# Norms applied where blocks leave PSUM, and piece-fed first blocks, in a two-layer transformer kernel

## The chip, the cores and the metric

One core of a Trainium2 chip runs the whole kernel in one launch. The metric is the device time of a launch in microseconds, lower is better: 4187.71 us before, the median of 3 runs (4187.01 to 4188.30).

## What is computed

Two blocks over 512 tokens of width 1024, in float32. The parts that the change touches are the feed-forward layers, the norms between sublayers and the conditioning of the second block:

```python
def first_block(...):
    h = x
    h = h + 0.5 * rmsnorm(swiglu(rmsnorm(h, ffn1_pre_w[l]), ffn1_w_gu[l], ffn1_w_down[l]), ffn1_post_w[l])
    u = rmsnorm(h, mix_pre_w[l])
    y = token_mixing(u, mem, w_in[l], ...)
    h = h + rmsnorm(y, mix_post_w[l])
    h = h + 0.5 * rmsnorm(swiglu(rmsnorm(h, ffn2_pre_w[l]), ffn2_w_gu[l], ffn2_w_down[l]), ffn2_post_w[l])

def rmsnorm(x, w):
    y = xf * lax.rsqrt(jnp.mean(xf * xf, axis=-1, keepdims=True) + EPS)
    return (y * w.astype(jnp.float32)).astype(x.dtype)
def swiglu(x, w_gu, w_down):
    g, u = jnp.split(x @ w_gu, 2, axis=-1)
    return (jax.nn.silu(g) * u) @ w_down
```

The second block takes shift, scale and gain vectors from `silu(cond) @ w_ada + b_ada` (two condition rows, 6 x 1024 columns), then runs a long convolution, a neighbourhood attention, a merge `x + g1 * (merged @ w_out)`, and a layer of 16384 experts.

## The kernel before

Features lie on the partitions: a tensor of 512 tokens is DC = 8 pieces of 128 x 512. Weights stream in units of eight 128 x 128 tiles. SyncE's queue loads a unit into a ring of RING = 4 slots, once GpSimd is done with the slot's last unit; ScalarE's `split` copies it to the rounded type (weights_hi, line 1015); GpSimd's `low` makes the rest (weights_lo, line 444); TensorE's `block_` runs three matmuls for each tile (lines 485 to 487: hi x hi, hi x lo of the operand, lo x hi) into one of four banks. So ScalarE splits unit n + 3 while TensorE uses unit n, and needs unit n - 1 to be used first. An operand has a high part (ScalarE) and a low part (VectorE subtracts: `low`, line 1556), made piece by piece.

The order of units is that of the list `PARTS`, and each engine's program is written out by hand in the order of the stages, with counting semaphores between them: pe_steps (tiles used), block_free (banks given back), square_ready and square_used (the two buffers of squares), operand_ready (pieces).

A norm runs so: ScalarE squares each piece (line 1076), TensorE sums over partitions with a matrix of ones in full float32 (`sums`, line 522, two matmul passes each, into bank 4), VectorE takes the mean (line 1542), ScalarE the root (line 1083), VectorE the reciprocal (line 1545); then `normed` multiplies each piece by gain and reciprocal (line 1572), ScalarE makes the high part (line 1090) and VectorE the low part.

At the launch SyncE loads vectors, constants, x (8 pieces) and then the units. TensorE sums the squares of x, runs four units of the conditioning matrix (`ada_unit`, lines 604 and 605, a stationary operand of four columns), and then `ffn("ffn1")`: a loop of 11 turns, each of two pairs of a gate and an up block, with an ada unit behind each block and an `ada_fold` (line 617) after the first. ScalarE takes silu of the gate bank (line 1129), VectorE multiplies it with the up bank (line 1597), which hands both banks back, and splits the product (lines 1600 and 1602); at the end of a turn it copies the ada rows (line 1623). Eight down blocks of 22 tiles follow, copied out by VectorE (line 1533).

After FFN1: eight sums of the branch, root, reciprocal; `post` scales each piece and adds it to the residual (lines 1582 and 1584); eight sums of the residual, root, reciprocal; `normed`; then the 16 blocks of the mix (hg_q, hg_f, hg_i, hg_og). The same two norms stand between wout1 (the last product of the mix, 8 blocks) and FFN2. After FFN2 ScalarE issues seven DMAs (lines 1332 to 1334) and then squares the branch; eight context blocks follow on TensorE. After wout2, whose blocks are added to the residual as they come out (line 2003), there is one norm.

```python
sums(DC, ONES, TOK)
sums(DC, ONES, TOK)
ready = pieces_of(DC)
for m in range(16):
    block_(DC, *x_ops(), ready=ready if m == 0 else None)
```

## Time and profile before

| | before |
|---|---|
| median of 3 runs | 4187.71 us |
| span of the profiled execution | 4185.5 us |
| around the span (median less span) | 2.2 us |
| TensorE busy | 3917.9 us, 94% |
| VectorE, ScalarE, GpSimd busy | 2118.2, 1313.0, 1605.8 us |
| mean granted TensorE clock | 0.970 |

The profile is of one execution. Its page gives the busy time of each engine, the span in 40 slices, the chain that ended last and the costliest groups of instructions. The other views used are the list of waits (which instruction waited for whom, in total, how often, and the longest), the timeline of a stretch (start, duration, engine, line, operation and tiles, and in brackets the idle time before and who ended it; equal instructions in a row are merged, with their count), the instructions of a line or a tile (min, median and max duration), and the busy time in given stretches with the granted clock. PEld is TensorE's weight load. A matmul's duration of 0.39 us overlaps the next one; starts are 0.227 us apart at full clock.

### The profile page before, as it was taken

The numbers are of one execution on the slowest core, as the hardware profiler recorded it, in microseconds if no ns is written. First come the engines' busy times: TensorE is split into PE (matmuls) and PEld (weight loads), VectorE is DVE, ScalarE is ACT, GpSimd is POOL, SyncE is SP. The second block draws the span as 40 slices with busy tenths as digits, with TensorE's granted clock in tenths as the row PEclk, the third lists the DMA queues.
The fourth block names the chain that finished last, engine by engine and source line by source line (L and its number), as shares of the span: only waits on it lengthen the run. The fifth ranks groups of instructions, "written<-read, shape, count | busy, mean of one in ns | idle before, by whom it ended". The sixth has DMA issues, their size and how long they took to land.

```text
span 4185.5 us, 51410 instructions
## 1 busy us (share of the span) xinstructions
PE 3917.9 (94%) x17790; PEld 3107.6 (74%) x17790; DVE 2118.2 (51%) x3673; ACT 1313.0 (31%) x1684; POOL 1605.8 (38%) x653
## 2 busy tenths in 40 slices
PE   7999897999998999689899999999999999999999
PEld 5777576777876887357766768777888888878887
DVE  3331335222244321567556534999994444357775
ACT  4332232233433222232324432335552222221211
POOL 6774242322442444223331134342224444444453
PEclk9999998999999999799999999999999999999999
DMA  5553232222342332212331223344555333435553
GB/s 165 159 157 105 64 95 66 83 77 85 117 150 65 96 100 91 62 48 78 91 90 62 93 85 114 118 126 151 192 186 169 115 115 103 143 125 183 204 175 130
DMA packets 201102, 484.94 MB, mean 116 GB/s; under 512 B 14184, under 2 KB 80680, under 8 KB 196298
## 3 DMA queue, kind: packets, MB, share of 16 engines
q1 hardware_dynamic: 176096, 430.82, 33.0%
q10 hardware_dynamic: 24874, 52.32, 3.5%
q8 instruction: 88, 1.44, 0.1%
q14 instruction: 44, 0.36, 0.0%
HBM read 418.07 MB, written 65.01 MB: 115 GB/s over the span
## 4 chain that ended last, share of the span: by engine, by line
PE 39%; DVE 9%; issue 1%; DVEq 1%; DMA 1%; ACT 0%; POOL 0%; SPq 0%; ACTq 0%; POOLq 0%
PE bank L485 11%; PE bank L486 11%; PE bank L487 11%; PE bank L937 2%; PE bank L673 1%; PE bank L638 1%; DVE matches L2061 1%; PE bank L545 1%; DVE reciprocal_root L1545 1%; DVE one_hot_j L2074 1%; DVE one_hot_i L2073 1%; DVE matches L2058 0%; PE bank L911 0%; DVE expert_ijg L2062 0%; DVE top_index L2032 0%
## 5 line engine op out<-in xcount | busy, mean ns | idle before, releaser
L444 POOL TENSOR_TENSOR weights_lo<-weights_raw,weights_hi 128x1024 fp32r<-128x1024 f32 x649 | 1605.6, 2481 | 2557.5 <-ACT weights_hi L1015 2556.9
L485 PE MATMUL bank<-operand_hi,weights_hi 128*128 128x512 f32 x2944 | 1184.2, 402 | 59.8 <-DVE operand_lo L1558 19.8
L1015 ACT ACTIVATE weights_hi<-weights_raw 128x1024 fp32r<-128x1024 f32 x649 | 682.8, 1057 | 1612.8 <-PE bank L487 1361.5
L486 PE MATMUL bank<-operand_lo,weights_hi 128*128 128x512 f32 x2944 | 1155.4, 392 | 0.0
L487 PE MATMUL bank<-operand_hi,weights_lo 128*128 128x512 f32 x2944 | 1154.8, 392 | 0.0
L485 PEld LDWEIGHTS bank<-operand_hi,weights_hi 128*128 128x128 f32 x2944 | 558.5, 190 | 192.6 <-issue 26.6
L487 PEld LDWEIGHTS bank<-operand_hi,weights_lo 128*128 128x128 f32 x2944 | 557.4, 189 | 119.2
L486 PEld LDWEIGHTS bank<-operand_lo,weights_hi 128*128 128x128 f32 x2944 | 559.2, 190 | 110.4 <-issue 3.2
L485 PE MATMUL bank<-expert_hi,weights_hi 128*128 128x512 f32 x1024 | 404.4, 395 | 6.9 <-DVE peer_sum L2113 6.8
L486 PE MATMUL bank<-expert_lo,weights_hi 128*128 128x512 f32 x1024 | 403.0, 394 | 0.0
L487 PE MATMUL bank<-expert_hi,weights_lo 128*128 128x512 f32 x1024 | 403.0, 394 | 0.0
L2113 DVE TENSOR_TENSOR peer_sum<-peer_sum,bank 128x512 f32<-128x512 f32 x128 | 85.9, 683 | 303.5 <-PE bank L487 303.5
L485 PEld LDWEIGHTS bank<-expert_hi,weights_hi 128*128 128x128 f32 x1024 | 192.8, 188 | 54.9 <-issue 7.7
L487 PEld LDWEIGHTS bank<-expert_hi,weights_lo 128*128 128x128 f32 x1024 | 192.8, 188 | 44.3
L486 PEld LDWEIGHTS bank<-expert_lo,weights_hi 128*128 128x128 f32 x1024 | 192.8, 188 | 43.7
L2073 DVE TENSOR_SCALAR one_hot_i<-iota,expert_ijg_t 128x128 f32<-128x128 f32 x512 | 200.7, 392 | 17.0 <-PE bank L937 14.7
L1597 DVE TENSOR_TENSOR hidden<-gate_silu,bank 128x512 f32<-128x512 f32 x44 | 30.3, 688 | 351.0 <-PE bank L487 351.0
L1462 ACT ACTIVATE gate_stage<-bank 128x512 f32<-128x512 f32 x128 | 136.5, 1067 | 121.3 <-PE bank L937 121.3
L2074 DVE TENSOR_SCALAR one_hot_j<-iota,expert_ijg_t 128x128 f32<-128x128 f32 x512 | 172.5, 337 | 0.0
L937 PEld LDWEIGHTS bank<-one_hot_j,one_hot_i 128*128 128x128 f32 x1024 | 133.4, 193 | 34.3 <-DVE one_hot_j L2074 23.0
L937 PE MATMUL bank<-one_hot_j,one_hot_i 128*128 128x128 f32 x1024 | 140.0, 280 | 12.3 <-DVE one_hot_j L2074 12.3
L2127 DVE TENSOR_TENSOR expert_lo<-expert_act,expert_hi 128x512 fp32r<-128x512 f32 x56 | 150.2, 2683 | 1.9
(349 smaller groups left out, 4455.1 us busy)
## 6 DMA issues: line engine op xcount, KB each, us to landing
weights_raw<-in_w_ffn_gu SPq DMA_DIRECT2D x132, 512.0 KB, 3.6
weights_raw<-in_w_peer SPq DMA_DIRECT2D x112, 512.0 KB, 3.7
weights_raw<-in_w_peer_ahead SPq DMA_DIRECT2D x72, 512.0 KB, 3.9
weights_raw<-in_w_peer_out SPq DMA_DIRECT2D x72, 512.0 KB, 3.7
peer_gates<-gate_stage SPq DMA_DIRECT2D x32, 1024.0 KB, 4.8
expert_gates<-peer_gates SPq DMA_DIRECT2D x16, 2048.0 KB, 9.1
weights_raw<-in_w_ffn_down SPq DMA_DIRECT2D x44, 512.0 KB, 3.5
weights_raw<-in_w_dil SPq DMA_DIRECT2D x44, 512.0 KB, 3.6
```

Of the source, the lines that this page charges most:

```text
L444: pool.tensor_tensor(LO[:, slot, :], RAW[:, slot, :], HI[:, slot, :].bitcast(F32), ALU.subtract).then_inc(sem("lo_ready"), 1)
L485: pe.matmul(out, wh, hi(k), start=(k == 0), stop=False)
L486: pe.matmul(out, wh, lo(k), start=False, stop=False)
L487: ins = pe.matmul(out, wl, hi(k), start=False, stop=(k == kc - 1))
L545: ins = pe.transpose(BANK[b][0:src.shape[-1], i * P:i * P + rows], src, IDENT[0:rows, 0:rows])
L937: ins = pe.matmul(BANK[5 + q % 2][:, u * P:(u + 1) * P], OI[:, s, :], OJ[:, s, :], start=True, stop=True)
L1015: act.activation(HI[:, slot, :], RAW[:, slot, :], ACT.Copy).then_inc(sem("hi_ready"), 1)
L1462: act.activation(STG[:, s, :, 4 * q:4 * q + 4].rearrange("p j t -> p t j"), BANK[5 + q % 2][:].rearrange("p (t j) -> p t j", t=4), ACT.Copy)\
L2073: dve.tensor_scalar(OI[:, u, :], IOTA[:], IJGT[:, 0, token], None, ALU.is_equal)
L2074: ins = dve.tensor_scalar(OJ[:, u, :], IOTA[:], IJGT[:, 1, token], IJGT[:, 2, token], ALU.is_equal, ALU.mult)
L2113: dve.tensor_tensor(ACC[:, c, :], ACC[:, c, :], BANK[(b0 + c) % 4][:], ALU.add)\
L2127: dve.tensor_tensor(WL[:, u, :], WF[:, u % 2, :], WH[:, u, :].bitcast(F32), ALU.subtract)\
```

## The change

- **Launch.** `ffn1_gu` is the first part, and the four ada0 units come after it. SyncE loads x piece 0, the first unit, the vectors, x pieces 1 to 3, the next three units, then the constants; ScalarE's queue loads x pieces 4 to 7. The operand of FFN1 is x times gain, without the root: ScalarE makes the high part as it scales (`scaled_high`), VectorE the low part in one instruction (`scaled_low`). The squares of x are summed after the first block, and the root is taken then.
- **Scaling at PSUM.** In both FFN loops VectorE multiplies the gate bank by the reciprocal root into gate_silu, ScalarE takes silu in place, and the product with the (unscaled) up bank goes on as before; the down blocks are multiplied by the reciprocal root as they are copied out. The first eight blocks of the mix (hg_q and hg_f) are scaled so too, from an operand without the root in residual_hi and residual_lo; the blocks from the ninth on use the normed operand as before, which is made beside the first eight.
- **Piece-fed blocks.** `blocks_together` runs three blocks side by side, piece by piece, with the sum of each piece's squares between, at the start of the mix and of FFN2.
- **Branch squares.** For FFN1, FFN2, wout1 and wout2 the squares are made as each block is copied out, and summed between the blocks (`sum_piece`).
- **Order.** The ada fold of a turn is done a turn later; the context norm of FFN2 uses bank 5.

The core of the diff:

```diff
-    ("ada0", 4), ("ffn1_gu", 4 * FC), ("ffn1_down", DC * FC // UNIT),
+    ("ffn1_gu", 4 * FC), ("ada0", 4), ("ffn1_down", DC * FC // UNIT),
...
+            load_x(0)
+            unit(a["w_ffn1_gu"][0], 0, 0)
+            sp.dma_start(VEC[:], a["vecs"]).then_inc(sem("vec_loaded"), 16)
+            for c in range(1, 4):
+                load_x(c)
+            for k in range(1, RING):
+                unit(a["w_ffn1_gu"][k], k, k)
+            for dst, src in ((ONES, "ones"), (IDENT, "ident"), (PAIR, "pair")):
+                sp.dma_start(dst[:], a[src]).then_inc(sem("const_loaded"), 16)
+            part("ffn1_gu", RING, 4 * FC - RING)
+            for name, _ in PARTS[1:-3]:
...
+            def sum_piece(c, bank=4):
+                if c == 0:
+                    claim(bank)
+                pe.wait_ge(sem("square_ready"), n["square"] + 1)
+                pe.matmul(BANK[bank][:], ONES[:], SQ[:, n["square"] % 2, :],
+                          start=(c == 0), stop=(c == DC - 1)).then_inc(sem("square_used"), 1)
+                n["square"] += 1
+                if c == DC - 1:
+                    n["sum"] += 1
+                    owner[bank] = ("sum_read", n["sum"])
+            def blocks_together(count, hi, lo, ready, in_loop=False):
+                u0, b0 = st.step // UNIT, st.block
+                if not in_loop:
+                    for i in range(count):
+                        claim((b0 + i) % 4)
+                for k in range(DC):
+                    ready(k)
+                    for i in range(count):
+                        if k == 0:
+                            pe.wait_ge(sem("lo_ready"), u0 + i + 1)
+                        slot, out = (u0 + i) % RING, BANK[(b0 + i) % 4][:]
+                        wh, wl = HI[:, slot, k * P:(k + 1) * P], LO[:, slot, k * P:(k + 1) * P]
+                        pe.matmul(out, wh, hi(k), start=(k == 0), stop=False)
+                        pe.matmul(out, wh, lo(k), start=False, stop=False)
+                        ins = pe.matmul(out, wl, hi(k), start=False, stop=(k == DC - 1))
+                        if k == DC - 1:
+                            ins.then_inc(sem("pe_steps"), UNIT)
+                    if k:
+                        sum_piece(k - 1)
+                sum_piece(DC - 1)
+                st.step += UNIT * count
+                st.told = st.step
+                st.block += count
+                if not in_loop:
+                    for i in range(count):
+                        n["freed"] += 1
+                        owner[(b0 + i) % 4] = ("block_free", n["freed"])
...
+                    first = isinstance(i, int) and i == 0
                     for u in range(4):
 
                         if u % 2 == 0:
                             wait(pe, sem("block_free"), freed + 4 * i + u - 2)
-                        block_(DC, hi, lo, in_loop=True, ready=ready if isinstance(i, int) and u == 0 else None)
+                        if first and not ada and u < 3:
+                            if u == 0:
+                                blocks_together(3, hi, lo, ready, in_loop=True)
+                        else:
+                            block_(DC, hi, lo, in_loop=True, ready=ready if first and u == 0 else None)
                         if ada:
                             if u == 0:
-                                ada_fold(i)
+                                if first:
+                                    pe.wait_ge(sem("const_loaded"), 48)
+                                    sums(DC, ONES, TOK)
+                                else:
+                                    ada_fold(i - 1)
                             ada_unit(u)
...
+                if ada:
+                    ada_fold(turns - 1)
+                    for u in range(4):
+                        ada_unit(u)
                 pe.wait_ge(sem("hidden_ready"), FC * (1 if name == "ffn1" else 2))
                 for m in range(DC):
                     block_(FC, lambda k: FH[:, k, :], lambda k: FL[:, k, :])
+                    if ada and m == 0:
+                        ada_fold(turns)
+                    if m:
+                        sum_piece(m - 1)
                     if name == "ffn2" and m == 1:
 
-                        sums(DC, ONES, NMEM)
+                        sums(DC, ONES, NMEM, bank=5)
+                sum_piece(DC - 1)
...
-            pe.wait_ge(sem("const_loaded"), 48)
-            sums(DC, ONES, TOK)
             operand(1)
-            for u in range(4):
-                ada_unit(u)
             ffn("ffn1")
             owner[5] = ("ada_rows_ready", 12)
             owner[6] = ("ada_added", 12)
-            sums(DC, ONES, TOK)
-            sums(DC, ONES, TOK)
-            ready = pieces_of(DC)
-            for m in range(16):
-                block_(DC, *x_ops(), ready=ready if m == 0 else None)
+            rest = (lambda k: TH[:, k, :]), (lambda k: TL[:, k, :])
+            blocks_together(3, *rest, pieces_of(DC))
+            for m in range(3, 8):
+                block_(DC, *rest)
+            operand(DC)
+            for m in range(8, 16):
+                block_(DC, *x_ops())
...
+            def scaled_high(dst, src, gain, name, value):
+                act.wait_ge(sem(name), value)
+                act.activation(dst, src, ACT.Copy, scale=gain).then_inc(sem("piece_high"), 1)
+            def residual_operand(hi, gain):
+                for c in range(DC):
+                    scaled_high(hi[:, c, :], HT[:, c, :], gain(c), "h_ready", n["h"] + c + 1)
+                    square(HT[:, c, :], TOK, "h_ready", n["h"] + c + 1)
+                n["h"] += DC
...
-                            act.wait_ge(sem("pe_steps"), UNIT * (n0 + u) + UNIT * 4 * mix * i)
-                            wait(act, sem("block_free"), freed0 + 4 * i + 2 * p - 2)
-                            act.activation(SG[:, p, :], BANK[(n0_block[0] + 2 * p) % 4][:], ACT.Silu)\
-                                .then_inc(sem("silu_ready"), 1)
+                            act.wait_ge(sem("gate_scaled"), silu0 + 2 * i + p + 1)
+                            act.activation(SG[:, p, :], SG[:, p, :], ACT.Silu).then_inc(sem("silu_ready"), 1)
...
+            def x_squares():
+                for c in range(DC):
+                    square(HT[:, c, :], TOK, f"x_loaded{c}", 16)
+                root(TOK)
+            split(0)
             for c in range(DC):
-                square(HT[:, c, :], TOK, f"x_loaded{c}", 16)
-            for k in range(3):
-                split(k)
+                scaled_high(XH[:, c, :], HT[:, c, :], vec("ffn1_pre", c), f"x_loaded{c}", 16)
+                if c == 2 or c == 5:
+                    split(c // 3 + 1)
+            ffn("ffn1", n["freed"], x_squares)
             root(TOK)
-            highs(XH, XF, DC)
-            units(4)
-            ffn("ffn1", n["freed"])
-            branch_squares(YT)
-            residual_squares()
-            highs(XH, XF, DC)
-            blocks(16)
+            blocks(1)
+            residual_operand(TH, lambda c: vec("mix_pre", c))
+            blocks(1)
+            root(TOK)
+            blocks(3)
+            highs(XH, XFM, 3)
+            blocks(1)
+            highs(XH, XFM, 3, None, 3)
+            blocks(1)
+            highs(XH, XFM, 2, None, 6)
+            blocks(9)
...
-            branch_squares(XF)
-            residual_squares()
-            highs(XH, XF, DC)
-            ffn("ffn2", n["freed"])
+            blocks_and_squares(XF)
+            residual_operand(XH, lambda c: vec("ffn2_pre", c))
+            ffn("ffn2", n["freed"], lambda: root(TOK))
...
-            branch_squares(YT)
+            root(TOK)
...
+                    if scaled:
+                        free(dve.tensor_tensor(dst[:, m, :], bank[:], RSTD[:], ALU.mult))
...
+            def scaled_low(dst, src, gain, high):
+                n["high"] += 1
+                dve.wait_ge(sem("piece_high"), n["high"])
+                dve.scalar_tensor_tensor(dst, src, gain, high.bitcast(F32), ALU.mult, ALU.subtract)\
+                    .then_inc(sem("operand_ready"), 1)
+                n["operand"] += 1
...
+                        dve.wait_ge(sem("pe_steps"), s0 + UNIT * (2 * p * mix + 1) + 4 * mix * UNIT * i)
+                        dve.tensor_tensor(SG[:, p, :], BANK[(b0 + 2 * p) % 4][:], RSTD[:], ALU.mult)\
+                            .then_inc(sem("gate_scaled"), 1)
...
+            def residual_low(lo, name, hi):
+                def beside(c):
+                    for d in ([c - 1] if c else []) + ([c] if c == DC - 1 else []):
+                        scaled_low(lo[:, d, :], HT[:, d, :], vec(name, d), hi[:, d, :])
+                return beside
+            post(YT, "ffn1_post", 0.5, residual_low(TL, "mix_pre", TH))
             rstd(DC, D, TOK)
-            post(YT, "ffn1_post", 0.5)
-            rstd(DC, D, TOK)
-            normed(XF, HT, XH, XL, TOK, lambda c: vec("mix_pre", c))
-            for z in (ZQ, ZF, ZI, ZOG):
+            copy_blocks(ZQ, 3, scaled=True)
+            def first_blocks(c):
+                if c == 3:
+                    copy_blocks(ZQ, 1, first=3, scaled=True)
+                if c == 7:
+                    copy_blocks(ZF, 1, scaled=True)
+            normed(XFM, HT, XH, XL, TOK, lambda c: vec("mix_pre", c), beside=first_blocks)
+            copy_blocks(ZF, 3, first=1, scaled=True)
...
-            post(XF, "mix_post", 1.0)
+            post(XF, "mix_post", 1.0, residual_low(XL, "ffn2_pre", XH))
             rstd(DC, D, TOK)
-            normed(XF, HT, XH, XL, TOK, lambda c: vec("ffn2_pre", c))
             ffn(1)
-            rstd(DC, D, TOK)
```

## Rows read from the trace of the kernel before

**Rows 1.** The page, part 1: busy us, share of the span, instructions.

```profile
PE 3917.9 (94%) x17790; PEld 3107.6 (74%) x17790; DVE 2118.2 (51%) x3673; ACT 1313.0 (31%) x1684; POOL 1605.8 (38%) x653
```

**Rows 2.** Instructions of line 1533: min/median/max ns, first and last start.

```profile
L1533 DVE COPY hg_q<-bank x4: 691/692/692, 504.8 to 521.1; 128x512 f32<-128x512 f32 x4
...
L1533 DVE COPY hg_og<-bank x4: 691/692/692, 570.0 to 586.3; 128x512 f32<-128x512 f32 x4
```

**Rows 3.** Waits of TensorE: us in total, times, longest.

```profile
PE bank L522 <- ACT squares L1076: 26.7, 8, 7.2
...
PE bank L485 <- DVE operand_lo L1556: 19.7, 8, 7.7
```

**Rows 4.** Timeline of the launch: start, us, instruction, idle before.

```profile
3.20 1.28 ACT L1235 ACT_TABLE_LOAD   x1
...
20.07 3.35 DVE L1545 RECIPROCAL reciprocal_root<-root 128x512 f32<-128x512 f32 x1 [2.91 <-ACT root L1083]
...
33.56 11.69 POOL L444 TENSOR_TENSOR weights_lo<-weights_raw,weights_hi 128x1024 fp32r<-128x1024 f32 x5 [10.26 <-ACT weights_hi L1015]
...
38.38 0.77 PE L485 MATMUL bank<-operand_hi,weights_hi 128*128 128x512 f32 x1 [0.54 <-POOL weights_lo L444]
...
47.58 0.39 PE L485 MATMUL bank<-operand_hi,weights_hi 128*128 128x512 f32 x1
```

**Rows 5.** Busy in a stretch at the launch; ahead of DMA share: PEclk.

```profile
38.00:41.00 3.00, 2.62 (x6) 2.15 (x7) 0.62 (x1) 1.06 (x1) 3.00 (x3) 0.50 0.76 244
```

**Rows 6.** The tile residual, 0 to 40 us.

```profile
L1076 ACT ACTIVATE squares<-residual x8: 629/629/632, 6.0 to 14.6; 128x512 f32<-128x512 f32 x8
...
DMA to landing us min/median/max: 3.4/5.6/6.7
```

**Rows 7.** Instructions of lines 1602, 2113 and 1092: min/median/max ns.

```profile
L1602 DVE TENSOR_TENSOR hidden_lo<-hidden,hidden_hi x44: 694/2676/2691, 54.8 to 1545.7; 128x512 f32 x44
...
L2113 DVE TENSOR_TENSOR peer_sum<-peer_sum,bank x128: 673/686/690, 3205.6 to 4181.6; 128x512 f32<-128x512 f32 x128
...
L1092 ACT ACTIVATE operand_hi<-operand,modulation x24: 706/722/724, 1868.9 to 2492.1; 128x512 fp32r<-128x512 f32 x24
```

**Rows 8.** Timeline between FFN1 and the mix.

```profile
462.96 7.60 PE L522 MATMUL bank<-squares,ones 128*128 128x512 f32 x16
...
475.44 0.75 DVE L1582 SCALAR_TENSOR_TENSOR branch_out<-branch_out,vectors,reciprocal_root 128x512 f32<-128x512 f32 x1
...
496.03 0.79 PE L485 MATMUL bank<-operand_hi,weights_hi 128*128 128x512 f32 x1 [7.55 <-DVE operand_lo L1556]
```

**Rows 9.** Timeline behind the FFN1 loop.

```profile
333.03 5.14 POOL L444 TENSOR_TENSOR weights_lo<-weights_raw,weights_hi 128x1024 fp32r<-128x1024 f32 x2 [1.62 <-ACT weights_hi L1015]
...
336.62 1.86 PE L617 MATMUL bank<-vectors,ada_rows 4*128 4x2 f32 x8 [3.94 <-DVE ada_rows L1623]
...
338.42 0.80 PE L485 MATMUL bank<-hidden_hi,weights_hi 128*128 128x512 f32 x1
```

**Rows 10.** Busy in stretches at the mix's start; ahead of DMA share: PEclk.

```profile
496.00:499.00 3.00, 2.97 (x7) 2.11 (x8) 3.00 (x5) 1.30 (x3) 0.00 (x0) 0.50 0.02 5
500.00:504.00 4.00, 3.40 (x13) 2.17 (x14) 3.51 (x6) 2.21 (x3) 0.52 (x1) 1.00 0.00 0
```

**Rows 11.** Timelines between wout1 and FFN2, and at FFN2's last pair.

```profile
1268.54 7.59 PE L522 MATMUL bank<-squares,ones 128*128 128x512 f32 x16
...
1301.73 0.77 PE L485 MATMUL bank<-operand_hi,weights_hi 128*128 128x512 f32 x1 [7.75 <-DVE operand_lo L1556]
...
1544.34 0.69 DVE L1597 TENSOR_TENSOR hidden<-gate_silu,bank 128x512 f32<-128x512 f32 x1 [6.80 <-PE bank L487]
```

**Rows 12.** Timeline behind FFN2.

```profile
1675.70 0.57 ACTq L1332 DMA_DIRECT2D positions<-in_feats  x1
...
1691.08 3.35 DVE L1545 RECIPROCAL reciprocal_root<-root 128x512 f32<-128x512 f32 x1 [0.70 <-ACT root L1083]
```

**Rows 13.** Timeline behind wout2.

```profile
2470.93 7.59 PE L522 MATMUL bank<-squares,ones 128*128 128x512 f32 x16
```

More of the change, by code:

```diff
@@ L1143, in ffn @@
                     act.dma_start(CT[:], a["ctx"]).then_inc(sem("ctx_loaded"), 16)
-                    units(6)
-                    for c in range(DC):
-                        square(CT[:, c, :], NMEM, "ctx_loaded", 16)
-                    root(NMEM)
-                    highs(CXH, CT, DC, lambda c: MOD[:, c, 1:2])
-                    units(DC * FC // UNIT - 6)
+                issued = 0
+                for m in range(DC):
+                    units(units_by(m) - issued)
+                    issued = max(issued, units_by(m))
+                    square(YT[:, m, :], TOK, "block_free", n["freed"] + m + 1)
+                    if name == "ffn2" and m == 0:
+                        units(6 - issued)
+                        issued = 6
+                        for c in range(DC):
+                            square(CT[:, c, :], NMEM, "ctx_loaded", 16)
+                        root(NMEM)
+                        highs(CXH, CT, DC, lambda c: MOD[:, c, 1:2])
                 n["freed"] += DC
@@ L1159, in blocks, with blocks_and_squares @@
                 n["freed"] += count
[L1161 to L1169 removed]
+            def blocks_and_squares(src):
+                for m in range(DC):
+                    blocks(1)
+                    square(src[:, m, :], TOK, "block_free", n["freed"])
                 root(TOK)
@@ L1227, in _ @@
             out_groups = [0]
+            for c in range(4, DC):
+                act.dma_start(HT[:, c, :], a["x"][:, c, :]).then_inc(sem(f"x_loaded{c}"), 16)
             act.wait_ge(sem("vec_loaded"), 16)
@@ L1535, in copy_blocks, with rstd @@
                         free(dve.tensor_scalar(dst[:, m, 0:width], bank[:, 0:width], bias(m), None, ALU.add))
-            def rstd(pieces, denom, width):
+            def rstd(pieces, denom, width, bank=4, out=None):
                 n["square"] += pieces
@@ L1704, in _ @@
                 .then_inc(sem("operand_ready"), 1)
+            for c in range(DC):
+                scaled_low(XL[:, c, :], HT[:, c, :], vec("ffn1_pre", c), XH[:, c, :])
             rstd(DC, D, TOK)
-            normed(XF, HT, XH, XL, TOK, lambda c: vec("ffn1_pre", c))
-            st.skip(4, 0)
-            ada_rows(0, st.step)
             ffn(0)
```

111 lines of the change are left out of this document (61 added, 50 removed).

## The prediction

> **What bounds the kernel now.** I read the page first: TensorE is busy 94% of the span [rows 1]; its work is the three split-precision matmuls of lines 485 to 487. A steady block of eight weight tiles is 24 such matmuls: the fourth block of hg_og is copied out at 586.3, the first of hg_q at 504.81, 15 blocks apart, so 5.43 us each [rows 2]. Time can only be won where TensorE stands still or does something else. The list of TensorE's waits shows where: on squares (line 522) and on operand_lo (line 485), 26.7 and 19.7 us [rows 3]. These lie at the launch and in the norms between stages, and the timelines of those places give the sum. All else is left as it is.
>
> **Launch.** Before, eight squares are summed, then a root (table load and activation), a reciprocal of 3.35 us, eight normed pieces, and only then FFN1's first block, at 38.38; the second begins at 47.58 with the first ada unit behind it [rows 4]. The granted clock was at half (0.50, 1.2 GHz) in 38 to 41 [rows 5]. Now the first blocks run on x times gain, and 1/rms is multiplied in by VectorE when gate and down blocks leave PSUM. Steps to the same point (first block, sums and one ada unit done):
> - x piece 0 and weight unit 0 are queued ahead of the vectors; x pieces 4 to 7 come from ScalarE's queue. x pieces took 3.4 us from issue to landing alone, 5.6 in the median, 6.7 at worst [rows 6]; the vectors are issued at about 1.9 us, behind 768 KB, beside up to 1 MB, so they land at some 7.5 us (6.3 to 9). Silu, a table load (1.28 [rows 4]), exp and the first weight split follow in ScalarE's order: about 3 us, to 10.4. GpSimd's low half of unit 0 (2.34 us, 11.69 for five [rows 4]) is ready at 12.9.
> - ScalarE makes eight pieces and three splits by about 18, 0.63 us a piece as for a square [rows 6] (to 0.72, the nearest row with a per-partition operand [rows 7]). VectorE's eight low pieces, 0.75 each, now run beside GpSimd's four low halves. Such a subtraction of two SBUF operands took 0.69 us alone but 2.68 in the median beside GpSimd [rows 7]: it lasts as long as GpSimd's instruction. One gets through per GpSimd instruction, so the last piece is ready at 22 to 25 instead of 18.5. First block done at about 25.
> - Its eight sums follow, 7.6 us as in [rows 8], more if the clock is still at half: I add 1. Then 0.9 for the ada unit: 34. Against 47.6 this is 13.6 us earlier. Bounds: 8.5 (vectors at 9, half clock through the sums) to 19.5 (vectors at 6.3, no blocking).
> - Behind it the root and reciprocal (5 us) are hidden: three more blocks and ada units (19 us) are allowed before TensorE needs a bank back.
>
> The Trainium skill has a rule that speaks against this part. "SBUF — State Buffer", on how the engine ports contend, says that the port pair shared by VectorE and GpSimd is locked for a whole instruction, and that a VectorE instruction with two SBUF inputs counts against a GpSimd one that reads SBUF. By that rule the launch comes out at its late bound for the low pieces; without it the ada unit would be done at 28 instead of 34. The trace agrees with its 2.68 against 0.69 [rows 7].
>
> The four ada0 units move behind the FFN1 loop: 16 matmuls of 0.227, **minus 3.6 us**. There TensorE already waited until 336.62 for ada_rows, which stands behind the blocked subtraction, and began the down blocks at 338.42 [rows 9]. That wait stays; GpSimd had the next two halves done at 338.17, so the ada units are fed. Bounds 3.6 to 6 (half clock, a late unit). The wait for hidden is covered by them.
>
> **FFN1 end and mix.** T0 = 462.96, the end of the last down block. Before: 7.60 of sums, reciprocal done 475.4, then the residual and its own sums, first mix block at 496.03, its copy at 504.81; the sixteenth ends at 586.1, T0 + 123.1 [rows 2, 8]. Now:
> - Six sums lie between down blocks: T0 moves by 6 x 0.95 = 5.7. This is no gain by itself: TensorE did them at the same price. Bound 5.2 (0.86, two passes of 0.43 with nothing between).
> - The last piece costs its latency: copy 0.2 + 0.69, square 0.67, sum 1.25, mean 0.75, root 0.66, reciprocal 3.38 = 7.6 after T0 + 5.7; before it was 12.45 after T0. So this step alone is 0.8 later; the three modulation gains, once hidden, add 0.6.
> - The second norm is off the path. VectorE needs 1.48 for the first residual piece, 1.39 for the second, then 0.75 for the first low half: TensorE starts at T0 + 5.7 + 11.6. Before, all eight pieces, sums, root, reciprocal and normed pieces came first.
> - Three blocks go together: nine matmuls a piece, 2.05 us; VectorE makes a piece in 2.05 (1.39 + 0.66), so TensorE with its sum (0.95) is the slower. The start is at half clock, as it was at 496 (0.50; 1.00 from 500 on) [rows 10]: 3.6 us for the first piece, then 7 x 2.05, then 8 x 0.95 of sums: 25.5. The fourth block hides mean, root and reciprocal (4.8) and the first scaled copy: wait 0.1.
> - End of sixteen: 5.7 + 11.6 + 25.5 + 5.4 + 0.1 + 12 x 5.43 = 113.5. **Gain 9.6.** Bounds 7 to 11: operand slower through blocking; sums at 0.86. The later operand_hi/lo pieces need VectorE and ScalarE only by the ninth block, some 20 us on; if that cover failed each late piece would cost about 1.3.
>
> **wout1 and FFN2.** T1 = 1268.54; FFN2 began at 1301.73 [rows 11], its fifth block at 1326.6 (the last multiply at 1544.34 is 40 blocks later, minus 0.2). T1 + 58.0. Now 5.7 + 11.0 + 25.5, fourth block 5.4; but here a bank comes free only after reciprocal, scale 0.69, silu 0.62, multiply 0.73: 4.8 + 2.1 = 6.9, that is 1.5 behind the fourth block. Fifth block at T1 + 49.1. **Gain 8.9**, bounds 6 to 10.5.
>
> **FFN2 end.** Before, seven DMA issues of ScalarE (3.7 us from 1675.70) stood ahead of the squares; the reciprocal began at 1691.08 [rows 12], T2 + 15.6 with T2 = 1675.50. Now the squares are done first and only the root waits for the issues: 5.7 + 1.6 + 3.8 + 0.66 = 11.8. **Gain 3.8**, bounds 1 to 5, as VectorE's post and context blocks behind it are the chain and are blocked by GpSimd as before.
>
> **wout2 end.** Only the squares move: 5.7 + 2.9 to the mean instead of 7.6 [rows 13]. **Loss 0.9**, bounds 1.5 to none.
>
> **Scaling in the loops.** 44 pairs get one more VectorE instruction on a PSUM bank. The like one, peer_sum, took 0.673 to 0.690 in 128 cases [rows 7], so it isn't blocked. The gate is then scaled and through silu 1.5 us after its block ends; the up block takes 5.4. The other 3.9 us are slack, and the bank is still handed back by the same multiply. ScalarE's splits behind that silu are needed two blocks or more later. Nothing.
>
> **Sum.** 13.6 - 3.6 + 9.6 + 8.9 + 3.8 - 0.9 = 31.4 us. The profiled span is 4185.5, the median 4187.7, 2.2 above (what lies around the span); against the span 4154.1, as a time 4156.3.
>
> **Rivals.**
> - The launch hardly gains: vectors late, VectorE's low pieces behind GpSimd one by one, clock at half through the sums. For it: the 2.68 [rows 7] and 0.50 in the launch [rows 5]. With a gain of 6 there, and residual pieces at their lower bounds (7 and 6): 6 - 4 + 7 + 6 + 3 - 1 = 17, 4171 us. It takes in 4166 to 4176.
> - Everything overlaps better: low pieces slip between GpSimd's instructions, sums cost 0.86: 19.5 - 3.6 + 11 + 10.5 + 4.5 = 42, 4146 us.
> - It doesn't do what it says: moved sums only trade places and piece-fed blocks are held by pieces, so that only FFN2's end and a little launch is left: under 8 us, 4182.
> - Slower: the longer gate chain. If gates came back later than the up block, each pair would wait, in both FFNs. It decides once scale and silu take over 5.4 us after the gate block and, as banks are four, TensorE has used up one more pair. A stall of 1 us in each of 44 pairs would cost 44, less 31: 4200. Against it: 3.9 us of slack, and VectorE's chain per pair of about 4.4 us after the up block in a period of 10.9.
>
> **Chances.** Forecast (24 to 37 us gained) 0.70; launch hardly gains 0.15; better overlap 0.09; no effect 0.03; slower 0.03. A measurement tells about 0.2%, 8 us, from no change. Faster 0.95, same 0.02, slower 0.03. The range takes in the first three but for the late end of the second: 4144 to 4173.
>
> **What would show it.** Right: FFN1's first block at 12 to 14 us and the second at 33 to 36; mix starting some 17 us after the last down block's old end, with sums between the blocks; FFN2 alike; reciprocal after FFN2 about 11 us behind the last down block less six sums; low pieces of 0.75 us at the launch in step with GpSimd's. Wrong: TensorE waiting in the FFN loops on the hidden multiply; piece-fed blocks slower than 3 us a piece; half clock over several pieces; vectors after 9 us.

## The result, and the profile of the changed kernel

The changed kernel takes 4181.42 us in the median of 20 runs (4175.24 to 4192.09), the kernel before 4191.0 in 20 runs beside them (4187.01 to 4198.73). The ratio is 0.9976, with a 95% interval of 0.9971 to 0.9982: about 10 us faster, where 31.4 were forecast. The profiled execution of the kernel before is one of its fastest (span 4185.5), that of the changed one has 4181.8, so that the two traces show a gain of 3.7 us only. Stages are therefore compared by their own durations, and totals by the ratios of runs.

Up to the experts the gain is there. The rows below are from timelines of the changed kernel and stand beside [rows 4, 9, 8, 11, 12]: the second block of FFN1, its first down block, the mixer's first matmul, the multiply of FFN2's last pair, the reciprocal behind FFN2.

```profile
37.32 0.39 PE L501 MATMUL bank<-operand_hi,weights_hi 128*128 128x512 f32 x1
...
333.82 0.46 PE L501 MATMUL bank<-hidden_hi,weights_hi 128*128 128x512 f32 x1
...
474.94 0.77 PE L569 MATMUL bank<-residual_hi,weights_hi 128*128 128x512 f32 x1 [9.21 <-DVE residual_lo L1674]
...
1523.92 0.69 DVE L1714 TENSOR_TENSOR hidden<-gate_silu,bank 128x512 f32<-128x512 f32 x1 [4.90 <-PE bank L503]
...
1666.12 3.35 DVE L1647 RECIPROCAL reciprocal_root<-root 128x512 f32<-128x512 f32 x1 [1.92 <-ACT root L1157]
```

From the list of instructions of a tile (min/median/max ns, first and last start), beside [rows 2]:

```profile
L1635 DVE COPY hg_og<-bank x4: 692/692/692, 556.2 to 572.5; 128x512 f32<-128x512 f32 x4
```

How far the changed kernel is ahead at these points and at three later ones, and what each stage added:

| up to | before | after | ahead | added by the stage | forecast |
|---|---|---|---|---|---|
| second block of FFN1 | 47.58 | 37.32 | 10.3 | +10.3 | +13.6 |
| first down block of FFN1 | 338.42 | 333.82 | 4.6 | -5.7 | -3.6 |
| last copy of hg_og | 586.3 | 572.5 | 13.8 | +9.2 | +9.6 |
| last multiply of FFN2 | 1544.3 | 1523.9 | 20.4 | +6.6 | +8.9 |
| reciprocal behind FFN2 | 1691.1 | 1666.1 | 25.0 | +4.6 | +3.8 |
| first one-hot of the peer gates | 2839.7 | 2814.6 | 25.1 | +0.1 | -0.9 |
| last one-hot | 3150.7 | 3145.7 | 5.0 | **-20.1** | nothing |
| last peer_sum | 4181.6 | 4177.9 | 3.7 | -1.3 | nothing |

The loss lies in one loop that no line of the change touches: VectorE makes two one-hot tiles for each of 512 tokens, 64 tokens a turn, and TensorE multiplies them; the first turn is written out, seven follow in a loop (hot_turn). Before, from the tile's list, the instructions and one of the lines that say what VectorE stood idle for ahead of them (us, times):

```profile
L2073 DVE TENSOR_SCALAR one_hot_i<-iota,expert_ijg_t x512: 268/276/2283, 2839.7 to 3150.7; 128x128 f32<-128x128 f32 x171
...
  issue: 3.0, 1
```

After:

```profile
L2213 DVE TENSOR_SCALAR one_hot_i<-iota,expert_ijg_t x512: 269/280/2292, 2814.6 to 3145.7; 128x128 f32<-128x128 f32 x171
...
  PE bank L1011: 33.7, 43
  issue: 25.2, 8
```

311.0 us before, 331.1 after, with 512 instructions of the same median length. What is new is idle time that nothing in the profile ends: "issue", once before, 8 times after. The busy times per 40 us (PE, PEld, DVE, ACT, POOL, then granted clock, DMA share, GB/s), first before, then after:

```profile
2934.00:2974.00 40.00, 38.63 (x233) 33.10 (x234) 38.39 (x135) 22.86 (x24) 9.54 (x4) 1.00 0.56 190
```

```profile
2934.00:2974.00 40.00, 36.42 (x221) 31.12 (x220) 35.37 (x124) 21.81 (x24) 9.56 (x4) 1.00 0.51 177
```

The clock is the same; VectorE loses 3 us per 40, and TensorE 2.2 with it. Before the change VectorE was busy for 96% of this stretch and TensorE for 97%, and from 2856 to 3146 VectorE waited 11.3 us in all for TensorE's one-hot matmuls and TensorE 9.4 us for the tiles. Neither has slack in which a stall of 3 us could be hidden. At the end of a turn (timeline of VectorE, after):

```profile
2934.98 0.35 DVE L2214 TENSOR_SCALAR one_hot_j<-iota,expert_ijg_t 128x128 f32<-128x128 f32 x1
2938.37 1.38 DVE L2213 TENSOR_SCALAR one_hot_i<-iota,expert_ijg_t 128x128 f32<-128x128 f32 x1 [3.05 <-PE bank L1011]
```

It stands still for 3.05 us and takes 1.38 in place of 0.28 for the next. This time the idle time is put down to TensorE, whose one-hot matmuls had read those buffers by 2935. What goes with it is in the list of DMA queues (packets, MB, share). On the page of the kernel after, where the one before had 44 packets and 0.36 MB:

```profile
q14 instruction: 76, 0.61, 0.0%
```

In the stretch 2930 to 3140, inside the loop, the same view shows no packet of this queue before, and after

```profile
q14 instruction: 25, 0.20, 0.4%
```

Packets of instructions of 8192 bytes, 25 in 210 us, some 5 per turn of 41 us. They also stand at the right moment: in the stretch 2934 to 2936, where VectorE comes to its stop, the view shows

```profile
q14 instruction: 2, 0.02, 3.8%
```

and from 2936 to 2938, while VectorE stands still, no packet of any queue. The change lengthens VectorE's program ahead of the loop by 23 instructions: the loop's body of 273 begins at place 2071 and no longer at 2048. (Places are counted in the program as written; what is loaded has more ahead of the loop, by the same number in every kernel here, so only differences between places tell something.)

### The profile page after: what moved, and what is told of

Read it like the earlier page. It is cut to its first block, busy times and chain, and to the rows that moved or that the text cites. A ratio compares the mean times of both kernels' runs of the same rounds, so it can differ in the third digit from the quotient of the medians.

```text
span 4181.8 us, 51355 instructions
## 1 busy us (share of the span) xinstructions
PE 3916.4 (94%) x17790; PEld 3114.6 (74%) x17790; DVE 2153.7 (52%) x3709; ACT 1316.7 (31%) x1692; POOL 1607.1 (38%) x653
## 3 DMA queue, kind: packets, MB, share of 16 engines
q8 instruction: 90, 1.47, 0.2%
## 4 chain that ended last, share of the span: by engine, by line
PE 33%; DVE 12%; issue 3%; DMA 2%; DVEq 1%; ACT 0%; SPq 0%; POOL 0%; ACTq 0%; POOLq 0%
PE bank L501 9%; PE bank L503 9%; PE bank L502 9%; PE bank L1011 2%; DMA expert_gelu_ahead<-peer_gelu_ahead 2%; DVE expert_act L2241 1%; PE bank L747 1%; PE bank L712 1%; DVE one_hot_j L2214 1%; DVE matches L2201 1%; PE bank L602 1%; DVE expert_hi L2245 1%; DVE one_hot_i L2213 1%; DVE reciprocal_root L1647 1%; PE bank L985 0%
## 5 line engine op out<-in xcount | busy, mean ns | idle before, releaser
L501 PE MATMUL bank<-operand_hi,weights_hi 128*128 128x512 f32 x2856 | 1154.4, 404 | 61.1 <-DVE operand_lo L1660 19.3
L503 PE MATMUL bank<-operand_hi,weights_lo 128*128 128x512 f32 x2856 | 1122.0, 393 | 0.0
L502 PE MATMUL bank<-operand_lo,weights_hi 128*128 128x512 f32 x2856 | 1122.0, 393 | 0.0
L501 PEld LDWEIGHTS bank<-operand_hi,weights_hi 128*128 128x128 f32 x2856 | 542.5, 190 | 189.9 <-DVE operand_lo L1660 25.5
L503 PEld LDWEIGHTS bank<-operand_hi,weights_lo 128*128 128x128 f32 x2856 | 541.2, 189 | 116.2
L502 PEld LDWEIGHTS bank<-operand_lo,weights_hi 128*128 128x128 f32 x2856 | 542.7, 190 | 110.1 <-issue 5.8
```

The costliest lines, as they stand in the source:

```text
L501: pe.matmul(out, wh, hi(k), start=(k == 0), stop=False)
L502: pe.matmul(out, wh, lo(k), start=False, stop=False)
L503: ins = pe.matmul(out, wl, hi(k), start=False, stop=(k == kc - 1))
```

## The experiments

Theory: a packet holds 128 instructions. A body of 273 touches three packets from most starts and four from 16 of 128; where it touches four, the first is gone when the loop jumps back and is fetched again, and the 2.9 us a turn that this takes (20.1 over the loop's seven turns) are bare, as neither VectorE nor TensorE has slack here. Rivals: another engine's program is the one fetched, or it is not the place at all but something that the edited stages leave behind.

The ratio is to runs of the kernel before beside these on the same chip; "loop" is the first to the last start of one_hot_i, from the tile's list.

| run | median us | ratio to before | loop us | q14 packets |
|---|---|---|---|---|
| e1_after_dve105 | 4161.96 | 0.9926 [0.9910, 0.9943] | 311.1 | 45 |
| e2_before_dve23 | 4210.46 | 1.0046 [1.0029, 1.0063] | 332.7 | 75 |
| e3_after_dve40 | 4162.14 | 0.9925 [0.9909, 0.9942] | 310.9 | 45 |
| e4_after_act61 | 4181.60 | 0.9972 [0.9961, 0.9984] | 332.7 | 75 |
| e5_short_loop | 4161.67 | 0.9929 [0.9912, 0.9945] | 311.0 | 44 |
| e6_launch_no_lock | 4158.63 | 0.9920 [0.9904, 0.9937] | 310.4 | 45 |
| e7_highs_lead | 4160.79 | 0.9924 [0.9907, 0.9940] | 310.3 | 45 |
| e8_one_block_fed | 4164.44 | 0.9930 [0.9914, 0.9947] | 311.2 | 45 |
| e9_after_dve16 | 4161.77 | 0.9931 [0.9911, 0.9950] | 311.0 | 45 |
| e10_before_dve7 | 4190.12 | 1.0000 [0.9990, 1.0011] | 311.1 | 44 |
| e11_combined | 4153.41 | 0.9913 [0.9896, 0.9929] | 311.1 | 43 |

**The place of the loop: e1 to e4.** The padding is a wait that has long been fulfilled, repeated between the query blocks:

```diff
-            copy_blocks(QT, 16)
+            for m in range(16):
+                for _ in range(12 + (m < 10)):
+                    dve.wait_ge(sem("vec_loaded"), 16)
+                copy_blocks(QT, 1, first=m)
```

About two such waits become one instruction. In e2 and e3 the counts are other ones. In e4:

```diff
             blocks_and_squares(HT)
+            for _ in range(122):
+                act.wait_ge(sem("vec_loaded"), 16)
```

> The changed kernel with 105 instructions that wait for nothing (waits on a semaphore that has long been reached) put into VectorE's program between the 16 query blocks, where VectorE idles; they move the body of VectorE's one-hot loop, 273 instructions long, from place 2071 of its program to 2176, the same remainder modulo 128 as before the change (2048). Theory (placement): the 20 us that the unedited one-hot loop lost are instruction fetches of that loop body, whose 8192-byte packets hold 128 instructions; with the old remainder the loop takes 311 us again and not 331, the packets of that queue fall from 76 to about 45, and the kernel takes about 4161 us, ratio to before 0.9929. Rival (the loop is slow because of another engine's shifted program or of data left by the edited parts): the loop stays at 331 us and the kernel at 4181, ratio 0.9976.

> The kernel before with 23 such instructions in VectorE's program between the query blocks, so that its one-hot loop begins at place 2071 as in the changed kernel; nothing of the change is in it. Theory (placement): the loop takes 331 us in place of 311 and the kernel about 4207 to 4211 us, ratio 1.0048, with some 30 packets more in the instruction queue. Rival (another cause that came with the change): 311 us and ratio 1.0000.

> The changed kernel with 40 such instructions, one-hot loop from place 2111 (remainder 63). Theory in the form 'the body must not touch a fourth packet of 128': 273 instructions touch three packets from most starts and four from about one start in eight, so this start is good too: loop 311 us, kernel 4161, ratio 0.9929. The form 'the start must be at the beginning of a packet' says: 331 us, 4181, ratio 0.9976.

> The changed kernel with 61 such instructions in ScalarE's program ahead of the peer stage, VectorE's left alone: ScalarE's loop over the one-hot gates moves from place 1871 to 1932. Rival (ScalarE's program, 6 instructions longer through the change, is what is fetched again): the loop time changes from 331 us, towards 311, and the ratio from 0.9976 towards 0.993. Theory (VectorE's placement): 331 us and ratio 0.9976 as without them.

All four came out as the theory has them. 105 idle instructions make the changed kernel some 20 us faster (0.9926 against 0.9976); 23 in the kernel before, with nothing of the change in it, make its loop 21.7 us longer and the kernel 18 us slower (4210.46 against 4192.26 beside it), with the same mark. Neither edit touches the program of any other engine. VectorE's idle time ahead of one_hot_i in e2, and e2's queue from 2930 to 3140:

```profile
  issue: 21.3, 7
```

```profile
q14 instruction: 24, 0.20, 0.3%
```

In e1 the same stretch has no packet. e3 refutes the form of the theory in which only the remainder of the kernel before is good, e4 the rival of ScalarE's program.

**How wide the bad band is: e9 and e10**, with 16 instructions more in the changed kernel and 7 in the kernel before.

> The changed kernel with 16 padding instructions, VectorE's one-hot loop from place 2087 (remainder 39 modulo 128). Theory (the body is fetched again only where its 273 instructions touch a fourth packet of 128, which 16 of 128 starts do, and remainder 23 is one of them): remainder 39 lies outside whatever 16 starts hold 23, so the loop takes 311 us and the kernel about 4162, some 29 us under before. Rival (a wider band of starts is bad, up to somewhere below the 63 of e3_after_dve40): 331 us and about 4181.

> The kernel before with 7 padding instructions, one-hot loop from place 2055 (remainder 7). Theory as for e9: remainder 7 lies outside too, the loop takes 311 us and the kernel 4190 as before, ratio 1.000. Rival (only a start at the very beginning of a packet is good): 331 us and about 4210, ratio 1.0046.

Both good: of the starts tried, 0, 7, 39, 63 modulo 128 are good and 23 is bad, so the bad band is under 32 wide, as a band of 16 must be. Its edges were not looked for.

**A shorter loop body: e5.**

```diff
-                for u in range(64):
+                for u in range(32):
...
-                        wait(dve, sem("gates_done"), 16 * i + u // 4 - 1)
-                    hot(slice(u, u + 1) if isinstance(i, int) else bass.ds(64 * i + u, 1), u % 8)
+                        wait(dve, sem("gates_done"), 8 * i + u // 4 - 1)
+                    hot(slice(u, u + 1) if isinstance(i, int) else bass.ds(32 * i + u, 1), u % 8)
...
-            with dve.Fori(1, GATE_TURNS) as i:
+            with dve.Fori(1, 2 * GATE_TURNS) as i:
```

> The changed kernel without any padding, but VectorE's one-hot loop turns over 32 tokens in place of 64 (16 turns in place of 8, a body of 137 instructions in place of 273). Theory (a body that touches four packets of 128 instructions is fetched again in every turn, one that touches three or fewer is kept): 137 instructions touch two or three packets wherever they begin, so the loop takes 311 us and the kernel about 4161, ratio 0.9927, with no packets inside the loop. Rival (each turn's jump costs by itself): twice as many jumps, the loop above 331 us and the kernel above 4181.

311.0 us without any padding and with twice the jumps: a jump inside what is held costs nothing that shows. But the edit also halves the turn that is written out ahead of the loop, so that the loop starts 64 places earlier, at 2007 and not at 2071 (remainder 87 and not 23). So e5 does not part the shorter body from the other start, and e11 below has the same place. That 137 instructions are kept wherever they begin follows from the theory; it was not shown by a run at a start like 2071. If it holds, this is the better repair, since the next edit ahead of the loop can't undo it.

The Trainium skill has the mechanism: "Runtime: NRT & Kernel Launch", section on instruction fetch mechanics, says that each engine holds a small window of its program, refilled block by block, and that a taken branch whose target has left the window waits for a DMA. The runs agree on the wait. The page's blocks are of 16 KiB; in this trace one instruction queue has packets of 16384 bytes (90 packets, 1.47 MB), and the one that grew has packets of 8192, so that for this queue the measured size is half the page's. That the window holds three of these and a fourth pushes the first out is my inference from the runs above, not something that a row shows. Two blocks of 256 instructions held would fit the starts tried just as well, as a body of 273 would then touch a third block from 16 of 256 starts. Nor is it shown why a turn has five packets and not four; one more fetched ahead, past the loop's end, would make five. What is shown is that the start of VectorE's loop alone switches the stall and the packets on and off.

**The launch: e6.** The forecast's largest term was 13.6 us and gave 10.3. The operand's low pieces (line 1674, all 16 of the kernel) and those of e6 (line 1676):

```profile
L1674 DVE SCALAR_TENSOR_TENSOR operand_lo<-residual,vectors,operand_hi x16: 740/748/2859, 13.4 to 1293.4; 128x512 fp32r<-128x512 f32 x16
```

```profile
L1676 DVE SCALAR_TENSOR_TENSOR operand_lo<-residual,vectors,operand_hi x16: 737/742/752, 13.4 to 1283.7; 128x512 fp32r<-128x512 f32 x16
```

```diff
-            for n in range(RING):
+            low(0, 0)
+            pool.wait_ge(sem("operand_ready"), 9)
+            for n in range(1, RING):
                 low(n, n)
```

> The kernel of e1_after_dve105 with one edit at the launch: GpSimd makes the low part of the first weight unit and then waits until VectorE has made all eight low pieces of the operand (now 11.72 us for 8, 0.75 us each elsewhere), before it makes those of units 1 to 3. Theory (the launch missed its forecast because VectorE's low pieces stood behind GpSimd's instructions): the eight pieces take about 6 us, the first block is paced by its matmuls at half clock (1.28 us a piece, where the first four now come 2.7 us apart), the second block starts about 3.5 us earlier, near 33.8, and the kernel takes about 4158.5, ratio 0.9918. Rival (the pieces are late for another reason, or unit 1 to 3 become late instead): no earlier than 37.3, 4162 or more.

The cause was right and its price too small. In the timelines eight pieces take 5.38 us in place of 11.73 (e1). The second block begins 6.6 us earlier and not 3.5, first e1, then e6:

```profile
36.33 0.39 PE L501 MATMUL bank<-operand_hi,weights_hi 128*128 128x512 f32 x1
```

```profile
29.75 0.39 PE L503 MATMUL bank<-operand_hi,weights_hi 128*128 128x512 f32 x1
```

The rest is speed of TensorE. In the changed kernel the first block's matmuls begin 0.43 us apart from 14.25 to 28.67 (in e1 to 26), through the gaps of 1.1 us that the late pieces leave; in e6, fed without gaps, they come 0.43 apart until 17.4 and 0.23 apart from 17.7 on. The spacing of 0.43 is that of stretches where the granted clock reads 0.50 (475 to 479 of the changed kernel), but here the clock reads 1.00 in both (14 to 17 and 18 to 21), so only the spacing of starts shows it. The median fell by 3.0 against e5 on the same chip; between that and 6.6 the runs don't decide.

The rule that the prediction drew from "SBUF — State Buffer" of the Trainium skill, a port pair locked for a whole instruction, is borne out: while GpSimd made its low halves the first four pieces came 2.7 to 2.8 us apart, one per GpSimd instruction, and with GpSimd held back each took 0.74.

**Who sets the pace of the piece-fed blocks: e7.** The pieces come 2.95 us apart (timeline of the changed kernel, first matmul of a piece):

```profile
487.54 0.79 PE L569 MATMUL bank<-residual_hi,weights_hi 128*128 128x512 f32 x1
...
490.03 1.02 PE L549 MATMUL bank<-squares,ones 128*128 128x512 f32 x2
490.49 0.79 PE L569 MATMUL bank<-residual_hi,weights_hi 128*128 128x512 f32 x1
```

and ScalarE stood 5.48 us once and 1.70 each time before a square. It looked as if its order held the pieces up.

```diff
-                for c in range(DC):
-                    scaled_high(hi[:, c, :], HT[:, c, :], gain(c), "h_ready", n["h"] + c + 1)
-                    square(HT[:, c, :], TOK, "h_ready", n["h"] + c + 1)
+                for c in range(DC + 1):
+                    if c < DC:
+                        scaled_high(hi[:, c, :], HT[:, c, :], gain(c), "h_ready", n["h"] + c + 1)
+                    if c:
+                        square(HT[:, c - 1, :], TOK, "h_ready", n["h"] + c)
```

> The kernel of e1_after_dve105 with ScalarE making the rounded piece c+1 before the square of piece c, where three blocks are fed piece by piece (in both places, ahead of the mixer and at the head of the second feed-forward unit); the number of square buffers stays two. Theory (the pieces come 2.95 us apart because the rounded piece stands behind a square that waits for the sum over the piece two before): the pace falls to about 2.6 us (ten matmuls of 0.23 us and one gap of 0.24), the two places gain 2 to 3 us each, the kernel takes about 4157.5, ratio 0.9915. Rival (VectorE's three operations per piece or the matmuls set the pace): 2.95 us stay, 4162, ratio 0.9926.

A miss. In the mixer the sums in e7 still come 2.96 us apart and hg_og ends at the same time (571.2 against 571.1 in e1); FFN2's head is 0.8 shorter (from the mean square of the mixer's output to the multiply of the third pair 52.2 us, in e1 53.0). TensorE itself is the pace in the mixer: nine matmuls of 0.233 are 2.10, and a float32 sum of squares adds 0.85, which makes 2.95. The down blocks of FFN1 show the same price: they are copied out every 15.34 us before, and every 16.19 to 16.26 with a sum between them. I had counted the sum as one matmul of 0.23 in this expectation, although the prediction had it right at 0.86 to 0.95. ScalarE's waits were those of an engine that is fast enough. Where FFN2's 0.8 comes from was not traced, and the medians of e7 and e5 (4160.79 and 4161.67) do not tell it from nothing.

**What feeding three blocks together is worth: e8.** Only one block is fed by pieces at either place, and the squares of the second output projection come behind its blocks again.

```diff
-            blocks_together(3, *rest, pieces_of(DC))
-            for m in range(3, 8):
+            blocks_together(1, *rest, pieces_of(DC))
+            for m in range(1, 8):
...
-            blocks_and_squares(HT)
+            blocks(DC)
+            for m in range(DC):
+                square(HT[:, m, :], TOK, "block_free", n["freed"] - DC + m + 1)
+            root(TOK)
```

> The kernel of e1_after_dve105 with parts undone at three places: in the mixer and in the second feed-forward unit only the first block is fed piece by piece and the next two follow whole; behind the second output projection the squares and their sums come after the eight blocks, as before the change. Theory: one block is paced by the 2.2 us that VectorE needs for a piece, so three blocks end about 5 us later at each of the two places (17.5 us of pieces and two blocks of 5.6, against 23.6), and the undone squares give back between 0.4 and 0.9 us (sums that stand between blocks cost the path 0.9 where the norm behind them does not wait for them); the kernel takes about 4171, ratio 0.995. Rival (the pieces hide nothing; the gain comes from the norm leaving the path alone): the two places lose under 1 us each and the kernel stays near 4162.

The mixer behaves as forecast: hg_og ends 3.9 us later (575.0 against 571.1). FFN2 does not: its multiply of the third pair comes 54.0 us after the mean square against 53.0. TensorE waits 1.5 us more for pieces there (10.1 against 8.6), but no longer for the multiply that hands back a bank (0.8 in e1) nor for a weight (0.5). So three blocks together win 3.9 us in the mixer and only 1.0 in FFN2; these waits (9.9 in all in e1, 10.1 and 0.6 for squares in e8) fit the 1.0, but why the same edit does not cost FFN2 as much as the mixer stays open. At the second output projection, from the first copy-out to the mean square:

```profile
2414.24 0.75 DVE L2144 SCALAR_TENSOR_TENSOR residual<-bank,modulation,residual 128x512 f32<-128x512 f32 x1 [1.13 <-PE bank L503]
...
2459.69 0.69 DVE L1645 TENSOR_SCALAR mean_square<-bank 128x512 f32<-128x512 f32 x1 [6.68 <-PE bank L538]
```

45.45 us in e8, and 46.11 in e1 (2410.45 to 2456.56): the squares between the blocks cost 0.7 there. All told 3.9 + 1.0 - 0.7 = 4.2, under half of the 9 us that the expectation gave; the median is 2.8 above that of e5 on the same chip.

**All that helps, together: e11** is the changed kernel with e5, e6, e7 and the last hunk of e8.

> The changed kernel with four edits together: the one-hot loop over 32 tokens (e5_short_loop), GpSimd's wait at the launch (e6_launch_no_lock), the rounded piece ahead of the square (e7_highs_lead), and the squares of the second output projection after its blocks as before the change (in e8_one_block_fed the stretch from the first block's end to the mean square took 45.5 us with them after and 47.1 with them between). Theory (the gains add, read against e5): 4161.7 less 5 for the launch (between the 3.0 of the medians and the 6.6 of the trace), less 0.8, less 1.6, about 4154, ratio 0.991, below both kernels. Rival (the launch's gain is given back by the clock or by later waits): 4159 or more, ratio 0.992.

The 47.1 us in that expectation are a slip of mine (the period of a block taken eight times where it comes seven); the rows say 46.11, so this edit brings 0.7 and not 1.6. The sum with it is 4155, and 4153.41 was measured: 0.9913 of the kernel before, where the changed kernel has 0.9976. So the gains add, as far as four runs can tell; terms of 0.7 and 0.8 can't be told apart in them.

## Why the prediction was wrong

**The step that failed is the first one, "All else is left as it is".** It set the unedited part of the kernel at nothing. The change lengthened VectorE's program by 23 instructions, and a loop far behind, from 2815 us on, lost 20.1 us by it. With the same code and the loop at another place the ratio is 0.9926, 0.9925, 0.9929 and 0.9931 (e1, e3, e5, e9); the forecast of 4156.3 against 4187.7 is 0.9925. None of the rivals had this: the slower one looked for a cause in the gate chain of the FFNs. The trace of before had what was needed to suspect it, VectorE busy 38.4 of 40 us in a loop with a long body, so that nothing hides a stall; the prediction took that stage as unchanged because nothing there was edited.

The other steps:
- **Launch, 13.6, was 10.3**, inside its bounds of 8.5 to 19.5. Silu of the vectors came at 8.34, within the 6.3 to 9. The first matmul came at 14.25, just past the 12 to 14: a small subtraction for cond_parts, which the prediction left out, took 2.36 us beside GpSimd's first low half and held VectorE's first low piece up to 13.41. The low pieces behind GpSimd were foreseen, the last done at 25.1 against the 22 to 25. What was too small is the time at half speed: starts 0.43 us apart lasted through the whole block, up to 28.67, where the prediction had the block done at about 25. Half speed over several pieces is one of the signs that it named for being wrong. The sums followed, and the ada unit was done at 37.3 and not at 34. e6 shows that pieces fed without GpSimd in the way, with the speed that comes with it, are worth 6.6.
- **ada0 behind the loop, -3.6, was -5.7**: 16 matmuls from 328.13 to 333.82, the first ten 0.43 us apart, as in the upper bound given (half clock); the granted clock there is 0.62:

```profile
328.00:334.00 6.00, 6.00 (x18) 2.00 (x19) 0.17 (x1) 2.95 (x3) 2.68 (x2) 0.62 0.28 97
```

- **FFN1 to the mixer, +9.6, was +9.2.** Right in its parts: the mixer starts 11.9 us after the end of the last down block (463.0 and 474.94; forecast 11.6), the sums between the down blocks cost 0.85 to 0.92 each (forecast 0.95, bound 0.86), the head is at half clock, and a piece takes 2.95 us (forecast 2.05 and 0.95). e8 shows the share of the second and third block, 3.9.
- **wout1 and FFN2, +8.9, was +6.6** over all from hg_og to FFN2's last pair, inside the bounds of 6 to 10.5; with the other traces of the same code (e1, e3, e4, e5, e9 against before, e2, e10) it is 6.1 to 8.8. e8 says that feeding three blocks together, against one, is worth only 1 here, where it is worth 3.9 in the mixer.
- **FFN2's end, +3.8, was +4.6**, and **wout2's end, -0.9,** is -0.7 by itself (its own terms, 5.7 + 2.9 against 7.6, make -1.0).
- **Scaling in the loops, nothing:** holds. The scaled copy takes 0.69 us, and from 50 to 325, inside the loop of FFN1, the list of waits has none of TensorE. Up to the experts the gain of 25.1 lies within the forecast's 24 to 37; the rivals of a gain of 17, of under 8 us and of a slower gate chain are out as mechanisms, although the changed kernel's time, 4181.42, happens to be the 4182 of the second of them.

One pair of traces fixes this only to some 3 us: the changed kernel, e1, e3, e4, e5 and e9 have the same code up to the experts but for the padding, and reach the first one-hot between 2813.0 and 2819.4. The stages gave 25.1 us in the pair of traces and 0.7% (some 30 us) in the medians of e1, e3, e5 and e9. The profiled execution of before, 4187.7 us, was 3.4 to 5.8 us faster than the medians beside these runs (4191.1 to 4193.5), so the two figures can be squared; that the forecast's ratio is met to 0.0006 is luck in part, as its steps were some 6 us too high in sum against the pair of traces.

## What to carry to other kernels

An edit that changes the number of instructions ahead of a hot loop is an edit of that loop: count the instructions of each loop body whose engine has no slack, and look for instruction packets inside it in the DMA view; if there are some, move the loop's start, which is shown to work, or shorten the body until, by the theory above, no start can make it straddle one packet too many. Where two engines share a port at the launch, hold back the one whose result is needed later. And before an engine's wait is taken for the brake, add up the slower engine's own instructions per period.

## What the runs showed of the hardware that was not expected

- A jump back in a loop of 273 VectorE instructions cost nothing that shows where the body began at place 2048, 2055, 2087, 2111 or 2176, and 2.9 us a turn where it began at 2071, in either kernel; some five packets of 8192 bytes of instructions per turn went with it.
- TensorE's matmuls began 0.43 us apart from 14.25 to 28.67, with three gaps of 1.1 us, while the granted clock of the profile read 1.00; fed without gaps (e6) they came 0.23 apart from 17.7 on.
- A matrix of ones in plain float32 against 128 x 512 squares took 0.85 us where a matmul of the rounded form took 0.23.
- A satisfied wait costs an idle engine nothing: the 16 query blocks between which e1 has its 105 take 81.7 us from first to last copy, 81.6 without them.
